# Output gate, spatial unit and half of the output projection done piecewise inside layer 0's scan

## The edit

The output gate's two projections, the spatial unit and the half of the output projection that reads the spatial unit's tiles become one generator, `spatial_unit`, of which the scan's interleaving takes one piece a round. A round takes one modulation chunk instead of up to two. The output projection's chunks are halved along the input (4 tiles each, 8 chunks), and each half adds to h. One pair of split buffers is lent to the scan as eight scan tiles, since the normalised input must stay in place while the scan runs; small scan tiles get buffers of their own. The fixed start of the SBUF layout and the dynamic DMA scratch shrink to make room.

```diff
-    def interleave(self, items, every=1, side=0):
+    def interleave(self, items, every=1, side=0, beside=iter(())):
         items, active = iter(items), []
         for n in count():
+            next(beside, None)
             if n % every == 0:
...
-            if self.order[self.prepared][3] and self.n_split - self.split_done >= SPLIT_SLOTS:
+            if self.order[self.prepared][3] and len(self.split_free) <= self.split_kept:
                 break
...
+    def lend_split(self):
+
+        self.split_kept = 0
+        return self.split_free.pop(0) if self.order is not None else (0, START)
+
+    def return_split(self, s, freed):
+        if self.order is not None:
+            self.split_free.append((s, freed))
...
+    def project_steps(self, name, at, ktiles, cols, n, sources, ready, finish):
+        i, chunk, hi, lo = self.next_chunk(name, at, ktiles * cols)
+        hi, lo = (x.rearrange("p (k n) -> p k n", k=ktiles) for x in (hi, lo))
+        for t in range(cols // P):
+            bank, freed = self.banks.take()
+            done, c = ("product", i, t), slice(t * P, (t + 1) * P)
+            self.add("project", chunk=chunk, hi=hi[:, :, c], lo=lo[:, :, c], n=n, sources=[sources(k) for k in range(ktiles)],
+                     ready=ready, banks=[(bank, freed)], first=True, last=True, done=[done])
+            if t == cols // P - 1:
+                self.done_with(i, done)
+            finish(t, bank, done)
+            yield
+        return done
...
-        for g in range(GROUPS_B):
-            bank, freed = self.banks.take()
-            t, t_freed = self.temps.take()
-            self.add("spatial", g=g, bank=bank, freed=freed, vb=vb, ws=ws_t[:, g, :], t=t, t_freed=t_freed,
-                     scale=self.vec("sgu", g), bias=sb[:, g, :], u=u_t[:, g, :])
-            self.banks.give(bank, ("spatial", g))
-            self.temps.give(t, ("spatial_out", g))
+        self.split_kept = 1
         for c in range(2):
             self.project_tokens("even_in", 4 + c, KD, 256, range(TT), src_t, ready, store_pairs(v, c, ACT.Copy))
-        for c in range(2):
-            self.project("even_in", 6 + c, KD, 256, n, src, ready, store(o_t, c, ACT.Sigmoid))
-        n_used = ("product", len(self.asked) - 1, 1)
-        for g in range(GROUPS_B):
-            self.split_out(mem["n_hi"][:, 4 + g, :], mem["n_lo"][:, 4 + g, :], u_t[:, g, :], ("spatial_out", g), n_used)
+
+        def gated_out(c, final):
+            return lambda t, bank, mk: self.add_gated(bank, mk, 2 * c + t, self.mod_scale(dest, 5), n, final)
+
+        def spatial_unit():
+            for g in range(GROUPS_B):
...
+                if g % 2:
+                    yield
+            for c in range(2):
+                n_used = yield from self.project_steps("even_in", 6 + c, KD, 256, n, src, ready,
+                                                       store(o_t, c, ACT.Sigmoid))
+            parted = [self.split_out(mem["n_hi"][:, 4 + g, :], mem["n_lo"][:, 4 + g, :], u_t[:, g, :],
+                                     ("spatial_out", g), n_used) for g in range(GROUPS_B)]
+            for c in range(4):
+                yield from self.project_steps("even_out", 4 + c, 4, 256, n, lambda k: src(4 + k), parted,
+                                              gated_out(c, False))
+
         self.low_on_pool = True
-        self.mlstm(q_t, k_t, v, lf, c_col, n_used)
+        beside = spatial_unit()
+        self.mlstm(q_t, k_t, v, lf, c_col, beside)
+        self.drain(beside)
         self.low_on_pool = False
 
         ready = self.head_norms(mem["e_vb"], o_t)
         for c in range(4):
-            self.project("even_out", c, KD, 256, n, src, ready,
-                         lambda t, bank, mk, c=c: self.add_gated(bank, mk, 2 * c + t, self.mod_scale(dest, 5), n))
+            self.project("even_out", c, 4, 256, n, src, ready, gated_out(c, True))
...
-        tiles = Buffers(mem["e_tiles"])
-        tiles.free = [(b, n_used) for b, _ in tiles.free]
+        tiles, shorts = Buffers(mem["e_tiles"]), Buffers(mem["e_shorts"])
...
+        slot, freed = self.lend_split()
+        for i in range(8):
+            tiles.give(mem["w_plain"][2 * slot + i // 4][:, i % 4 * TOK:(i % 4 + 1) * TOK], freed)
...
-        self.interleave([item(d, step) for step in range(TT) for d in range(2)], 2, 2)
+        self.interleave([item(d, step) for step in range(TT) for d in range(2)], 2, 1, beside)
...
-    base = [16512]
+    base = [1152]
...
-        "even_out": chunks(a["even_w_out"][0], 256),
+        "even_out": np.concatenate([chunks(a["even_w_out"][0][i * W_A:(i + 1) * W_A], 256) for i in range(2)]),
...
-    nc = bacc.Bacc("TRN2", target_bir_lowering=False, num_devices=1)
+    nc = bacc.Bacc("TRN2", target_bir_lowering=False, num_devices=1, dynamic_dma_scratch_size=1024)
```

More of the change, by code:

```diff
@@ L199, in __init__ @@
         self.raw_free = [START] * RAW_SLOTS
-        self.split_free = [START] * SPLIT_SLOTS
+        self.split_free, self.split_kept = [(s, START) for s in range(SPLIT_SLOTS)], 0
         self.slot_of, self.split_ready = {}, {}
-        self.n_split = self.split_done = 0
         self.half_split = None
@@ L259, in prepare @@
             return
-        width, s = self.order[i][2], self.n_split % SPLIT_SLOTS
-        self.n_split += 1
+        width = self.order[i][2]
+        s, freed = self.split_free.pop(0)
         self.slot_of[i] = s
@@ L264, in prepare @@
         self.add("split_hi", i=i, out=self.mem["w_hi"][s][:, 0:width], raw=self.mem["raw"][i % RAW_SLOTS][:, 0:width],
-                 landed=self.landed(i), freed=self.split_free[s])
+                 landed=self.landed(i), freed=freed)
         self.half_split = i
@@ L309, in done_with @@
         if self.order[i][3]:
-            self.split_free[self.slot_of[i]] = freed
-            self.split_done += 1
+            self.split_free.append((self.slot_of[i], freed))
         else:
             self.raw_free[i % RAW_SLOTS] = freed
+    def lend_split(self):
[4 more added lines that the diff above has]
+            self.split_free.append((s, freed))
     def modulation(self, name, at, pair, dest, bias, sections):
@@ new lines, in spatial_unit @@
+        def spatial_unit():
+            for g in range(GROUPS_B):
+                bank, freed = self.banks.take()
+                t, t_freed = self.temps.take()
+                self.add("spatial", g=g, bank=bank, freed=freed, vb=vb, ws=ws_t[:, g, :], t=t, t_freed=t_freed,
+                         scale=self.vec("sgu", g), bias=sb[:, g, :], u=u_t[:, g, :])
+                self.banks.give(bank, ("spatial", g))
+                self.temps.give(t, ("spatial_out", g))
+                if g % 2:
[8 more added lines that the diff above has]
+                                              gated_out(c, False))
@@ L731, in head_norms @@
             self.temps.give(t, ready[-1])
-        return ready + [ready[-1]] * (KD - HEADS)
+        return ready
     def columns_of(self, id, bank, m, rows, out, bias, give=True):
@@ L752, in log_steps, with mlstm @@
         self.add("log_end", id=id, out=out, e1=e1, tmp=tmp, x=x, sign=sign)
-    def mlstm(self, q_t, k_t, v, lf, c_col, n_used):
+    def mlstm(self, q_t, k_t, v, lf, c_col, beside):
         mem, small = self.mem, self.mem["small"]
@@ L783, in item @@
             big_m, big_freed = tiles.take()
-            floor, floor_freed = tiles.take()
+            floor, floor_freed = shorts.take()
             dec, dec_freed = tiles.take()
@@ L813, in item @@
             c_loc, c_loc_freed = self.banks.take() if more else (None, START)
-            rden, rden_freed = tiles.take()
+            rden, rden_freed = shorts.take()
             self.add("scan_out", **fixed, num=num, num_freed=num_freed, den=den, den_freed=den_freed, s=s, qi=qi, kw=kw,
@@ L827, in item @@
             self.banks.give(den, ("scan_abs",) + e)
-            tiles.give(floor, ("scan_rden",) + e)
+            shorts.give(floor, ("scan_rden",) + e)
             yield
@@ L832, in item @@
             self.add("scan_wide", **fixed, r_bank=r_bank, r_freed=r_freed, rden=rden, r=r, rt_freed=rt_freed)
-            tiles.give(rden, ("scan_wide",) + e)
+            shorts.give(rden, ("scan_wide",) + e)
             self.banks.give(r_bank, ("scan_r",) + e)
@@ L839, in item @@
             tiles.give(r, ("scan_h",) + e)
-        self.interleave([item(d, step) for step in range(TT) for d in range(2)], 2, 2)
+        self.interleave([item(d, step) for step in range(TT) for d in range(2)], 2, 1, beside)
         for tile, _ in lent:
             self.temps.give(tile, ("scan_h", 1, TT - 1))
+        self.return_split(slot, ("scan_h", 1, TT - 1))
     def rope(self, out, bank, m, rows, cos, sin, turn):
@@ L2426, in place @@
         return t
+    mem["e_c0"] = place("e_c0", [P, HEADS, HEAD])
+    mem["e_c1"] = place("e_c1", [P, HEADS, HEAD])
+    mem["e_shorts"] = [place(f"e_short{i}", [P, P]) for i in range(8)]
+    mem["e_tiles"] = [place(f"e_tile{i}", [P, TOK]) for i in range(4)]
```

(4 more changed lines are left out.)

## The program it belongs to

```python
def _even_mixer(nx, nc, w_in, w_out, ...):                      # cut
    (q, k, v), fw, bw, o, uv = _even_stream_inputs(n, w_in, ...)  # n @ w_in, conv on q and k
    h_f, _ = _mlstm_chunkwise(q, k, v, *fw, state)              # 4 chunks of 128 tokens in order
    h_b, _ = _mlstm_chunkwise(*_flip((q, k, v)), *bw, state)    # and in reverse order
    return _even_output(h_f + flip(h_b), o, uv, ...)

def _even_output(hsum, o, uv, mnorm, sgu_g, ws, sb, w_out):
    hn = hsum * lax.rsqrt(jnp.mean(hsum * hsum, axis=-1, keepdims=True) + EPS) * mnorm
    h_a = jax.nn.sigmoid(o) * hn                                # needs the whole scan
    h_b = _spatial_gating(uv, sgu_g, ws, sb)                    # needs nothing of the scan
    return jnp.concatenate([h_a, h_b], axis=-1) @ w_out

h = h + mod[:, 5] * y                                           # then the next feed-forward
mod = silu(c) @ ada_w[layer] + ada_b[layer]                     # the modulation, 9 sections per layer
```

## Baseline

| | before |
|---|---|
| time, median of 3 runs | 2639.38 us (2638.49 to 2641.48) |
| the profiled execution | 2640.1 us, its span 2638.3 us |
| mean granted TensorE clock | 0.962 |
| PE busy | 2471.1 us (94%) |
| DVE busy | 1157.7 us (44%) |
| ACT busy | 977.9 us (37%) |
| POOL busy | 224.6 us (9%) |
| chain of waits that ended last | PE 84%, DVE 8%, ACT 4%, issue 3%, DMA 1% |

### One profiled run, no edit

How to read it: one execution, slowest core, us unless ns; L and a number is a source line. 1 busy time by engine, 2 the same in 40 slices (tenths; PEclk the granted TensorE clock), 3 DMA queues, 4 the chain that set the end, 5 groups by cost and what they waited for, 6 DMA issues and landing times.

```text
span 2638.3 us, 35322 instructions
## 1 busy us (share of the span) xinstructions
PE 2471.1 (94%) x14874; PEld 2015.9 (76%) x14874; DVE 1157.7 (44%) x1937; ACT 977.9 (37%) x1537; POOL 224.6 (9%) x79
## 2 busy tenths in 40 slices
PE   7999999998869999999999999989999977988997
PEld 4777777896647888877777887569987855767997
DVE  3323234234644333334223334845554576642654
ACT  4221223343233322223222223654444544554543
POOL 0000000000020000000000002120003452123000
PEclk8999999999969999999999999989999988999998
DMA  7445442317621223223445332124642201113452
GB/s 270 188 149 221 167 152 96 111 66 287 238 98 64 102 82 126 74 96 113 184 168 201 136 107 86 51 80 153 204 156 86 90 9 46 53 49 112 153 197 83
DMA packets 52495, 336.62 MB, mean 128 GB/s; under 512 B 5616, under 2 KB 7664, under 8 KB 19952
## 3 DMA queue, kind: packets, MB, share of 16 engines
q1 hardware_dynamic: 52336, 334.35, 35.5%
HBM read 333.28 MB, written 1.05 MB: 127 GB/s over the span
## 4 chain that ended last, share of the span: by engine, by line
PE 84%; DVE 8%; ACT 4%; issue 3%; DMA 1%; DVEq 0%; SPq 0%; POOL 0%; ACTq 0%
PE bank L1425 83%; PE bank L1434 2%; DVE temp L1941 1%; DVE column L2214 1%; ACT w_hi L1754 0%; DMA raw<-ada 0%; DMA h<-tokens 0%; DVE temp L2230 0%; DVE l_q L2205 0%; ACT n_hi L1797 0%; DVE w_lo L1953 0%; DVE h L2254 0%; DVE temp L2201 0%; DMA raw<-even_out 0%; DVE e_tile L2115 0%
## 5 line engine op out<-in xcount | busy, mean ns | idle before, releaser
L1425 PE MATMUL bank<-n_hi,w_hi 128*128 128x512 f32 (+1 forms) x2312 | 818.9, 354 | 27.8 <-issue 12.1
L1425 PE MATMUL bank<-n_hi,w_lo 128*128 128x512 f32 (+1 forms) x2312 | 809.6, 350 | 0.0
L1425 PE MATMUL bank<-n_lo,w_hi 128*128 128x512 f32 (+1 forms) x2312 | 809.6, 350 | 0.0
L1953 DVE TENSOR_TENSOR w_lo<-raw,w_hi 128x2048 fp32r<-128x2048 f32 (+2 forms) x204 | 412.4, 2024 | 587.9 <-ACT w_hi L1754 587.9
L1754 ACT ACTIVATE w_hi<-raw 128x2048 fp32r<-128x2048 f32 (+3 forms) x247 | 419.0, 1698 | 504.1 <-DMA raw<-ffn_in 201.9
L1425 PEld LDWEIGHTS bank<-n_hi,w_hi 128*128 128x128 f32 x2312 | 446.0, 193 | 92.9 <-issue 23.5
L1425 PEld LDWEIGHTS bank<-n_hi,w_lo 128*128 128x128 f32 x2312 | 445.2, 193 | 55.8
L1425 PEld LDWEIGHTS bank<-n_lo,w_hi 128*128 128x128 f32 x2312 | 446.2, 193 | 53.0
L2381 POOL TENSOR_TENSOR w_lo<-raw,w_hi 128x2048 fp32r<-128x2048 f32 (+2 forms) x43 | 176.9, 4120 | 2150.3 <-ACT w_hi L1754 2150.3
L1425 PE MATMUL bank<-a_hi,w_hi 128*128 128x512 f32 (+1 forms) x880 | 307.9, 350 | 0.0
L1425 PE MATMUL bank<-a_hi,w_lo 128*128 128x512 f32 (+1 forms) x880 | 305.3, 347 | 0.0
(11 more groups left out here) (313 smaller groups left out, 2458.6 us busy)
## 6 DMA issues: line engine op xcount, KB each, us to landing
raw<-ffn_in SPq DMA_DIRECT2D x88, 1024.0 KB, 5.5
raw<-ada SPq DMA_DIRECT2D x72, 1024.0 KB, 5.0
raw<-ffn_out SPq DMA_DIRECT2D x32, 768.0 KB, 4.2
raw<-mod SPq DMA_DIRECT2D x24, 1024.0 KB, 4.9
raw<-up SPq DMA_DIRECT2D x22, 1024.0 KB, 4.8
raw<-ffn_out SPq DMA_DIRECT2D x32, 640.0 KB, 3.9
raw<-even_in SPq DMA_DIRECT2D x12, 1024.0 KB, 4.8
raw<-mix_out SPq DMA_DIRECT2D x8, 1024.0 KB, 4.7
```

The source lines that it names most:

```text
L1425: return pe.e.matmul(out, lhs, rhs, start=start, stop=stop, skip_group_check=True)
L1953: tt_(out, raw, hi.bitcast(F32), ALU.subtract).then_inc(*up("w_lo", i))
```

## Forecast, written ahead of the run

TensorE's in-order queue was taken to bound the kernel nearly everywhere except layer 0's scan. Stretches before and after shrink 48 us, scan grows some 13, feed-forward 20: 15 us gained, so 2624 us, range 2606 to 2645.

## Timing with the edit

Faster: a run takes 0.86% less time than it did.

The changed kernel takes 2617.18 us (median of 4 runs, 2614.65 to 2619.34) beside 2639.49 us for the kernel before: a ratio of 0.9914, 95% interval 0.9902 to 0.9927, so 22 us less. Its profiled execution took 2614.65 us, with a span of 2612.9 us and a mean granted clock of 0.969.

The account below looks back on a forecast made before the run.

Parts of the forecast that it names:

- the gain is the idle time that gets filled: Scan of layer 0: TensorE's work stays unchanged, so the gain is the idle time there that the moved work fills.
- half of some 20 us of idle TensorE time filled by the pieces: First 118 us of the scan: at 18% idle they hold about 20 us, half of it expected to be filled.
- TensorE's work was only moved: Scan and its neighbours: projections and spatial unit move in, 14 modulation chunks move out, TensorE's work unchanged.
- 1.42 us a chunk in both places: Scan and following feed-forward: two modulation chunks took 2.83 us, so the 14 moved are 20 us, paid in full.
- the smaller weight chunks: Scan's tail: the 6.20 us output weight wait goes and GpSimd's 8.98 us of splits are halved, some 6 to 8 us.
- Some 48 us out of the stretches before and after: Before and after the scan: two moved projections at 22 to 24 us each plus spatial products, shrinking by 48 us.
- The scan longer by 13 us: Scan of layer 0: with the moved work in and 14 modulation chunks out, it grows by some 13 us.
- The feed-forward longer by 20 us: Feed-forward after the scan: 14 modulation chunks fall into it, 20 us paid in full, TensorE being busy 40 of 40 us.

## Looking back

### Why the prediction was right, and for the wrong reason

The forecast was 2624 us and faster; 2617.2 us was measured. Direction and range held, the mechanism did not.

**The main cause of the 22 us is the modulation chunks that left the scan, not the pieces put into it.** With one number changed in the kernel before, one chunk a round instead of two, the kernel took 2622.1 us, a ratio of 0.9934 where the whole change has 0.9914: 17 of the 22 us. With all the change in place but every piece run ahead of the scan, it took 2615.6 us (0.9918), as fast as with them interleaved (0.9914). The 17 us are not a fixed share. The chunk number is worth 15 us where the pieces run ahead of the scan (2630.6 us with two chunks a round), and some 11 us as the last step of the whole change (0.9956 with the pieces interleaved and two chunks a round); the rest of the change is worth 5 to 12 us, likewise by order, so that in the last order the two are about equal. Both shorten the scan's end, which may be why they overlap. Whether the place of the pieces matters while there are two chunks a round (0.9956 interleaved, 0.9973 ahead) stays open, as these intervals overlap.

**The step that failed: "the gain is the idle time that gets filled", with half of some 20 us of idle TensorE time filled by the pieces.** On balance the pieces filled none. Projection pieces and scan take 164.2 us interleaved and 165.0 us one after the other, with TensorE idle for 19.9 and 19.4 us; interleaved, TensorE also waits 5.6 us for the spatial unit's split tiles. The idle time did shrink against the kernel before (34.5 us), but it shrinks likewise with the chunk number alone, to 24.1 us (121.4 less 97.3 busy). That TensorE's work was only moved, and so only idle time could be gained, was sound for the most part: of the 25.4 us between the two profiled spans 16.7 us are idle time of TensorE, and 8.7 us are its busy time (2471.1 and 2462.4 us for 14874 products in both), at a mean granted clock of 0.962 and 0.969. I then put the filling down to the thing moved in, and did not ask how much idle time the thing moved out had been making.

**The chunks were mis-sized at both ends, from a row that was misread.** I took 1.42 us a chunk in both places, 20 us for 14, so that the move would be free. It came from a row of the chain, 32 products in 2.83 us from 718.42 us on, taken for two chunks. The trace of the kernel before has one chunk's 16 products there, and 16 of the scan's own:

```profile
718.25 1.06 PE L1425 MATMUL bank<-e_q,e_k 128*128 128x128 f32 x8
719.15 1.06 PE L1425 MATMUL bank<-e_tile,matrices 128*128 128x128 f32 x8
720.13 1.07 PE L1425 MATMUL bank<-raw,silu_c 128*32 128x256 f32 x16
```

As TensorE's own time for a chunk it is near the truth by luck (the next chunk starts 1.37 us after this one). But in the scan the 14 cost 34.4 us in the old layout and 29.5 us in the new one; in the feed-forward they cost 13 to 18 us. Of the 34.4 us, 27.9 us lie ahead of the scan's last running maximum, the VectorE step with which its last step begins: 16 more chunks at 1.74 us each there, 1.39 us of it busy. The other 6.5 us are the scan's end (35.4 against 28.9 us), where the kernel before has fewer chunks. There two small additions of its chunks took 3.08 and 4.33 us on VectorE beside GpSimd's weight splits, and TensorE waited 7.4 us; TensorE also waited 4.7 us for ScalarE between a chunk's products and the turning (transposing) of their rows; and the granted clock was 0.64, with one chunk a round 0.86. How much of the 6.5 us each of these makes, no run shows.

**The scan takes one chunk a round cheaply, and not two.** Ahead of its last running maximum the scan takes 84.9 us with no chunk, 92.5 us with 16 and 120.4 us with 32. The first 16 add 15.2 us of busy time on TensorE and 7.6 us of time, so here idle time is filled, 7.6 us of it. The next 16 add 22.2 us of busy time and 5.7 us of idle time. Over the whole scan it is 104.4, 121.4 and 155.8 us. Taking all chunks out is no better: the kernel then takes 2632.9 us, since the 22 that were cheap in the scan cost 30.0 us behind it.

**The scan's end: right in kind, and not separated from the rest.** I gave the smaller weight chunks 6 to 8 us. From the last running maximum on, the scan takes 35.4 us before, 28.9 us with one chunk a round alone, 24.2 us with two chunks a round and the pieces ahead, and 21.7 us after. The wait for an output weight chunk, 6.20 us on the chain, is gone after, and still there with one chunk a round alone (5.22 us). With two chunks a round and the pieces ahead, so that of the change only layout, halved weight chunks and order are left, the kernel gained 7 us (0.9973): the scan's end is 11.2 us shorter, but the pieces take 52.7 us ahead of the scan, for work that took some 45 us in the kernel before. Once there is one chunk a round, about 5 us (0.9934 against 0.9914) are left to all of this together, and the intervals of the two ratios overlap. That it is the smaller splits beside VectorE is read from the traces only.

**The other terms.** Some 48 us out of the stretches before and after: 45.3 us (25.3 before the scan, that is 26.7 less the 1.4 by which that execution was ahead before it came to the changed part, and 20.0 after it). The scan longer by 13 us: 8.4 us. The feed-forward longer by 20 us: 13.4 us. Three terms, each off by a few us, made a sum that was close, and that was luck: by the same reasoning the kernel with the pieces ahead of the scan would take 2636 us or more, and it took 2615.6 us.

### What to carry to other kernels

When a change moves one thing into a stretch and another out of it, price both from that stretch: run each alone, since one number may carry the gain, and run them in both orders, since two parts may save the same time. Look up in the trace what a row of the chain merges before taking a price from it. Work put into an in-order queue beside a chain of short steps is cheap only up to a point; here that lay between one and two chunks a round. The price of a chunk on TensorE (about 1.4 us) was too high for the first of a round (0.48 us) and too low for the second (1.74 us), and it left out what the chunks' small VectorE steps do beside GpSimd's splits at the scan's end. Idle time on the page is not room: the first chunk of each round filled 7.6 us of it, the 14 pieces on top of that none. That a piece at a fixed place in the queue fills idle time only where the engine waits at that place is my reading; no run shows it by itself.

### What the runs showed of the hardware

Some VectorE steps stand still beside GpSimd's weight splits. An addition on 128x4 values that takes 0.16 us elsewhere took 4.28 us, and one on 128x512 values 4.36 us instead of 0.69, while GpSimd split three weight chunks in 13.91 us. Both have two inputs in SBUF. A sum over a PSUM bank kept its 0.16 us in the same stretch. The timeline of the kernel before with one chunk a round as its only edit:

```profile
709.99 13.91 POOL L2381 TENSOR_TENSOR w_lo<-raw,w_hi 128x2048 fp32r<-128x2048 f32 x3 [709.55 <-ACT w_hi L1754]
...
715.16 4.36 DVE L2181 TENSOR_TENSOR e_vb<-e_vb,e_tile 128x512 f32<-128x512 f32 x1
719.44 0.16 DVE L1958 TENSOR_REDUCE mod<-bank 128x4 f32<-128x16 f32 x1
719.64 4.28 DVE L1960 TENSOR_TENSOR mod<-mod,vectors 128x4 f32<-128x4 f32 x1
```

The two additions took nearly as long as one split (13.91 us for three). Beside splits of half the size (2.37 and 2.35 us) in the changed kernel, the same two steps took up to 2.27 us:

```profile
731.57 2.27 DVE L1998 TENSOR_TENSOR mod<-mod,vectors 128x4 f32<-128x4 f32 x1
734.75 2.19 DVE L2219 TENSOR_TENSOR e_vb<-e_vb,w_plain 128x512 f32<-128x512 f32 x1
```

In the Trainium skill, GPSIMD Engine Reference, section Architecture, the physical ports of GpSimd to SBUF are said to be shared with VectorE; these rows agree with that, though no run here took the splits off GpSimd by itself.

The granted clock of the whole scan went with the share of time that TensorE was busy: 0.88 with no chunk (busy 74.55 of 104.4 us, 71%), about three quarters of the time at 2.4 GHz and the rest at 1.2 GHz; 0.89 with two chunks a round (78%); 0.95 with one (80%). At the scan's end it did not: 0.64 in the kernel before with TensorE busy for 18.53 of 35.4 us (52%), and 0.79 with no chunk, busy for 9.24 of 19.5 us (47%).
